# Leaving blocks transposed one slot later, input blocks scaled one slot earlier, in layer 0 of a two-layer decoder

## The edit

Four things move. The transposes and the eviction of a leaving block go from `off` 6 to `off` 7, and the store of the evicted block from 7 to 8. GpSimd's inverse root of an input block goes from two to three slots ahead of its transposes. VectorE's scaling of an input block goes from one to two slots ahead, in the passes from 0 on. The numbering of the two banks follows.

```diff
@@ the bank of each item
-    for _k, _off in [(k, off) for c, k, off in out_blocks(_it, _s) if off == 6]:
+    for _k, _off in [(k, off) for c, k, off in out_blocks(_it, _s) if off == 7]:
@@ sync_program
-                    if off == 7 and b < 12:
+                    if off == 8 and b < 12:
                         sp_.wait_ge(s_xn1, b + 1)
@@ pool_program
-                for b in ahead(it, s, 2):
+                for b in ahead(it, s, 3):
                     if b >= 8:
                         inverse_rms(b)
@@ pe_program
-                    if off == 6:
+                    if off == 7:
                         b = CH[c][0] + k
                         bk = rotate()
                         pe.wait_ge(s_xs1, b + 1)
@@ dve_program
-                for b in ahead(it, s, 1):
+                for b in ahead(it, s, 2 if it >= 0 else 1):
                     scale_block(b)
```

## What the kernel has to compute

```python
def swa_conv_mixer(h, pos, w_in, sinks, conv_w, conv_b, ln_g, ln_b, w_pw2, w_out):   # layer 0
    q, k, v, g_a, glu_in, g_b = _split(h @ w_in, AB_SPLITS)
    q, k = apply_rope(q), apply_rope(k)          # 8 query heads of 64, 2 key heads
    a = sliding_window_sink_attention(q, k, v, sinks) * jax.nn.silu(g_a)      # window 128
    u = glu_in[..., :CONV_CHANNELS] * jax.nn.sigmoid(glu_in[..., CONV_CHANNELS:])
    c = jax.nn.silu(layer_norm(causal_depthwise_conv(u, conv_w, conv_b), ln_g, ln_b))   # 31 taps
    c = (c @ w_pw2) * jax.nn.silu(g_b)
    return jnp.concatenate([a, c], axis=-1) @ w_out

def stick_breaking_mixer(h, w_in, w_out):        # layer 1: 16 heads of 64, full causal
    q, k, v, g = _split(h @ w_in, SB_SPLITS)
    o = stick_breaking_attention(q, k, v)
    return (o * jax.nn.silu(g)) @ w_out
```

## Baseline

| what | value |
|---|---|
| median of 3 runs | 1335.67 us (1334.96 to 1335.82) |
| the profiled execution: time, span | 1332.9 us, 1331.0 us |
| TensorE matmul busy, whole span | 1115.4 us (84%) |
| VectorE / ScalarE / GpSimd busy | 925.1 / 922.6 / 590.8 us |
| TensorE busy in 120 to 200, 200 to 300, 300 to 360 us | 72.68, 81.97, 48.01 us |
| TensorE busy in 360 to 400, 400 to 440, 440 to 470 us | 35.56, 32.02, 22.71 us |
| granted clock of TensorE, mean of the core | 0.947 to 0.954 of full speed |

### One profiled run, no edit

How to read it: one execution, slowest core, us unless ns; L and a number is a source line. 1 busy time by engine, 2 the same in 40 slices (tenths; PEclk the granted TensorE clock), 3 DMA queues, 4 the chain that set the end, 5 groups by cost and what they waited for, 6 DMA issues and landing times.

```text
span 1331.0 us, 27145 instructions; the slowest of 8 cores (1327.6 to 1331.0 us)
## 1 busy us (share of the span) xinstructions
PE 1115.4 (84%) x8496; PEld 504.4 (38%) x8496; DVE 925.1 (69%) x1212; ACT 922.6 (69%) x1487; POOL 590.8 (44%) x556
## 2 busy tenths in 40 slices
PE   2678986887887896788998999899889989987797
PEld 1333442343444353234343343343343433432243
DVE  2453465455455343699998998999999989989833
ACT  2757363355354432898988988988989889889833
POOL 2000152062051412565565555655655555555556
PEclk9898998999989897899999999999999999989799
DMA  9971731330334624220020200200200200050023
GB/s 197 190 124 33 164 109 35 107 116 16 106 112 85 175 56 127 48 33 1 1 33 1 33 1 1 33 2 1 33 2 1 33 1 1 2 169 23 1 95 158
DMA packets 58233, 82.02 MB, mean 62 GB/s; under 512 B 15568, under 2 KB 44496, under 8 KB 58096
## 3 DMA queue, kind: packets, MB, share of 16 engines
q1 hardware_dynamic: 40640, 61.06, 15.5%
q0 software_dynamic: 17456, 19.24, 10.0%
HBM read 70.04 MB, written 20.45 MB: 68 GB/s over the span
## 4 chain that ended last, share of the span: by engine, by line
PE 43%; ACT 19%; DVE 17%; issue 14%; POOL 5%; DMA 1%; ACTq 1%; DVEq 0%; POOLq 0%; SPq 0%
PE ps L681 9%; DVE arena L1427 6%; PE ps L850 5%; PE ps L843 5%; ACT ps L1183 4%; ACT arena L1168 4%; ACT arena L1177 3%; PE ps L827 3%; PE ps L937 3%; PE ps L949 3%; PE ps L926 2%; POOL arena L656 2%; PE ps L903 2%; DVE arena L1289 2%; DVE arena L1417 2%
## 5 line engine op out<-in xcount | busy, mean ns | idle before, releaser
L636 POOL TENSOR_TENSOR arena<-arena 128x512 f32<-128x512 f32 (+1 forms) x296 | 372.7, 1259 | 320.2 <-DVE arena L1417 243.7
L1427 DVE TENSOR_TENSOR arena<-arena,ps 128x1024 bf16<-128x1024 f32 (+1 forms) x296 | 355.5, 1201 | 16.9 <-ACT ps L1183 13.9
L1168 ACT ACTIVATE arena<-ps 128x1024 f32<-128x1024 f32 x288 | 293.0, 1017 | 0.7 <-PE ps L909 0.7
L1417 DVE SCALAR_TENSOR_TENSOR arena<-arena 128x512 f32<-128x512 f32 (+1 forms) x296 | 229.4, 775 | 39.7 <-ACT arena L1168 34.7
L1183 ACT ACTIVATE ps<-ps 128x512 f32<-128x512 f32 (+1 forms) x296 | 171.0, 578 | 80.7 <-PE ps L926 45.5
L850 PE MATMUL ps<-arena 128*128 128x512 bf16 (+1 forms) x832 | 200.0, 366 | 1.8
L681 PE MATMUL ps<-arena 128*128 128x512 bf16 (+3 forms) x840 | 174.0, 355 | 28.2 <-DVE arena L1280 11.4
L1177 ACT ACTIVATE arena<-arena 128x512 bf16<-128x512 f32 x288 | 179.5, 623 | 0.5 <-POOL arena L636 0.4
L949 PE MATMUL ps<-arena 128*64 128x256 bf16 x1152 | 134.0, 293 | 25.3 <-DVE arena L1427 16.8
L926 PE MATMUL ps<-arena 128*128 128x512 bf16 x288 | 113.0, 392 | 23.8 <-ACT arena L1177 23.6
L681 PEld LDWEIGHTS ps<-arena 128*128 128x128 bf16 x840 | 83.2, 102 | 109.0 <-issue 48.8
(11 more groups left out here) (132 smaller groups left out, 1390.6 us busy)
## 6 DMA issues: line engine op xcount, KB each, us to landing
arena<-x SPq DMA_DIRECT2D x32, 512.0 KB, 6.8
arena<-w POOLq DMA_DIRECT2D x13, 1024.0 KB, 11.2
hd<-arena SPq DMA_DIRECT2D x17, 512.0 KB, 2.8
arena<-hd SPq DMA_DIRECT2D x16, 512.0 KB, 11.0
out<-arena SPq DMA_DIRECT2D x16, 512.0 KB, 2.7
arena<-arena SPq DMA_DIRECT2D x32, 135.0 KB, 4.1
arena<-wout POOLq DMA_DIRECT2D x2, 2048.0 KB, 29.7
x1d<-arena SPq DMA_DIRECT2D x12, 256.0 KB, 3.0
```

Source lines behind the costliest of these rows:

```text
L636: e.tensor_tensor(out=sx[g % 2][0:p, :, 0:w], in0=e_sb[g % 4][0:p, :, 0, 0:w], in1=e_sb[g % 4][0:p, :, 1, 0:w], op=ALU.add).then_inc(s_s, 1)
L1168: e.activation(out=e_sb[g % 4], in_=zs.rearrange('p (s r q) -> p s r q', s=2, r=2), func=AF.Exp).then_inc(s_e, 1)
L1417: e.scalar_tensor_tensor(out=eb[0:p, :, 1, 0:w], in0=eb[0:p, :, 0, 0:w], scalar=1.0, in1=eb[0:p, :, 1, 0:w], op0=ALU.add, op1=ALU.mult).th ...
L1427: e.tensor_tensor(out=out, in0=e_sb[g % 4][0:p, :, :, 0:w], in1=X.unsqueeze(2).to_broadcast([p, 2, 2, w]), op=ALU.mult).then_inc(s_a, 1)
```

## A guess before measuring

Layer 0 was taken as bound by a TensorE-VectorE chain with short waits, not one full engine. Removable waits were 8.9 + 7.5 + 1.3 = 17.7 us, about 10 kept: 1335.7 - 10 = 1326 us, range 1317 to 1335.

## Timing with the edit

New time over old: 0.9891, so faster.

The changed kernel takes 1321.45 us (median; before beside it 1335.74 us). The ratio of the executions compared is 0.9891, with a 95% interval of 0.9875 to 0.9907: 14.3 us or 1.1% less, clearly faster. The forecast was 1326 us, in a range of 1317 to 1335.

The account below looks back on a forecast made before the run.

Parts of the forecast that it names:

- The cause of the waits: Layer 0: TensorE's transposes wait for scaling that VectorE runs behind rotary products, about 0.69 us each; 17.7 us can go.
- The last two leaving blocks gain nothing: End of layer 0: later transposes of the last two leaving blocks save nothing, as TensorE has little else to do.
- Somewhat over half of 17.7 us stays, about 10 us: Layer 0: of 17.7 us of removable TensorE waits, later waits take a part back; about 10 us is kept.
- Both kinds of wait: Layer 0: 8.9 us before input-block transposes, 7.5 and 1.3 us before leaving-block transposes, added to 17.7 us.
- Layer 1 keeps its time: Layer 1, after about 518 us: its time does not change, so the whole gain comes from layer 0.
- The way to the other side: Layer 0: later evictions delay VectorE, earlier inverse root stalls GpSimd; 0.5 us for some 16 blocks, 1342 us; slower: 0.10.

Follow-up runs that it names:

- the repeat: The whole change run again against the kernel before, beside its halves on one chip: ratio 0.9906 (0.9868 to 0.9944), 12.5 us faster.

## Looking back

### Why the prediction was right, and where it missed

The main cause of the 14.3 us is that three input blocks are now scaled before VectorE's rotary products instead of behind them. TensorE had stood idle 3.73, 1.89 and 3.06 us ahead of their transposes, and on every core it ran at half clock for 3 us or more behind the longest of these waits. With the scaling of these three blocks moved ahead alone the kernel took 12.3 us less (ratio 0.9908, 0.9879 to 0.9936), and in the four passes of layer 0 this was 6.2 us of idle time and 4.8 us of TensorE's busy time; with that of the six other input blocks alone it took no less (1.0014, 1.0000 to 1.0027).

Point by point:

- **The cause of the waits.** The forecast said that the waits came from order on VectorE, the scaling behind the rotary products of about 0.69 us each, and would go. They went: between 170 and 440 us the waits for the input scaling fell from 8.9 to 0 us, and those for the leaving scaling from 7.5 to 0.8 us. One leaving block is still not quite scaled in time (0.76 us). The cause does not hold for the two shortest of the eight waits. The 0.24 us at 304.68 us came behind an eviction of 1.22 us, not behind rotary products. Ahead of the 1.26 us at 461.00 us VectorE itself stood idle for GpSimd's inverse root (L600), as its timeline before shows. More lead removed these waits too.

```profile
459.17 1.68 DVE L1385 TENSOR_SCALAR arena<-arena 128x1024 bf16<-128x1024 f32 x1 [1.85 <-POOL arena L600]
```

- **The last two leaving blocks gain nothing.** Right: their waits are 5.30 and 3.37 us after, 5.30 and 3.36 us before.
- **Somewhat over half of 17.7 us stays, about 10 us.** This term was mis-sized. As idle time alone, about half of it was gained, near the estimate: over the four passes of layer 0 TensorE's idle time fell by 8.7 us (56.8 to 48.1), and waits for ScalarE's exponential and for VectorE took much of the rest. The sum left out the clock. In the first pass TensorE's mean granted clock rose from 0.935 to 0.976 and its busy time fell from 90.8 to 86.7 us for the same work, 4.1 us, of which the other passes gave 0.7 us back. That the clock follows the idle waits and has a price of its own was shown by filling them: with the old order and 52 useless matmuls inside six of these waits the kernel was 6.8 us faster (ratio 0.9949, 0.9917 to 0.9981), its own matmuls in the four passes took 280.6 us instead of 289.6, and behind the two filled waits of the first pass the clock stood at 1.00, where it had been 0.50 and 0.51. That 1321.45 us still lies in the range is in part luck: the lower end, 1317, stood for all of the 17.7 us of idle time being gained, and what led from the 8.7 us of idle time to 14.3 us was the clock and layer 1, for which the sum had no term.
- **Both kinds of wait were added alike.** The sum took 8.9 us of waits for input blocks and 8.8 us for leaving blocks and applied one share to both. They don't count alike. With the input blocks' part alone the kernel took 11.7 us less (0.9912, 0.9894 to 0.9930), more than its waits: in the four passes 6.8 us of idle time and 4.7 us of busy time. With the leaving blocks' part alone it took 3.1 us less (0.9977, 0.9966 to 0.9988), and in the four passes of layer 0 that part gained nothing (346.4 us both times). Its waits went, but idle time fell by 1.2 us only and busy time rose by as much. In the last pass the transposes had covered a wait for ScalarE's exponential, which grew from 0.24 to 1.09 us at one place once they stood a slot later; in the second the mean clock fell from 0.948 to 0.922, for a reason that stays open. Added up, the halves give 14.8 us; the two runs of the whole gave 14.3 and 12.5 us.
- **Layer 1 keeps its time.** Not quite: it took 2.8 us less in the profiled execution, 1.3 us less in the repeat, 2.2 us less with the leaving part alone and 0 us less with the input part alone. Its instructions are the same in all of them, and the cores of a single execution spread from 808.6 to 814.1 us in it. The 2.8 us came with a higher clock (mean 0.968, 0.959 before; TensorE 4.6 us less busy), which the repeat did not show (0.960). So much of it is scatter of the clock; whether the leaving part has a share in it stays open.
- **The way to the other side.** A price of later evictions exists, but it is small: TensorE's waits for an attention step of VectorE rose from 1.4 to 4.0 us over layer 0. It stayed far below what the three input blocks gave. The 1342 us of this rival is no plain sum of its terms either: 16 blocks at 0.5 us are 8 us, and 1335.7 + 8 is 1343.7; no run shows the 0.5 us.

### What to carry to other kernels

Where an in-order engine waits for a small step of another engine, look at what stands ahead of that step in the other's program; moving 0.77 us of scaling ahead of 2.8 us of rotary products was worth 12.3 us for three blocks. Price a wait of TensorE together with the granted clock behind it: here pass 1 got back 6.0 us of idle time and 4.1 us of clock. Before moving work out of the way of one wait, see whether it was covering another: the transposes that were moved one slot later gave 4.0 us in two passes and took 4.0 us in the two others, part of it by the clock.

### What the runs showed of the hardware

- On the slowest core TensorE's clock fell to 0.50 of full speed within 1.5 us of the end of idle times of 2.95 and 3.73 us (the first with gaps of 0.56 and 0.70 us ahead of it), and stayed there for about 3 us of full work. Behind an idle time of 1.83 us, after the change, it stayed at 1.00.
- The length of one wait does not settle it. In one execution of the kernel before, the clock fell on all eight cores around the 2.95 and 3.73 us waits, but on five of the eight around the 2.49 us wait and on five around the 3.06 us wait, and these were not the same five.
- Matmuls of no use in the waits kept it at 1.00, and the kernel got faster with more work (ratio 0.9949, 0.9917 to 0.9981). The Trainium skill, "TensorE: Matmul & The Clock Gate", section "HAM oscillation — how this bites in real kernels", describes a kernel that falls to half clock at every wait for data; here the waits are for another engine's 0.77 us step, and the trace agrees for the two longest waits of the first pass, not for every wait.
- The eight cores do the same work, yet pass 1 took from 109.2 to 112.0 us on them before and from 99.3 to 102.3 us after, with mean clocks from 0.91 to 0.95 and 0.97 to 0.98. Before, this is the clock: the idle times lie close together (19.2 to 20.7 us), and the two cores that took 112.0 us are those at 0.91. After, the cores that took 102 us also stood idle for longer (14.2 to 15.3 us, against 12.9 to 13.8 on the others).
